# Order of the weight buffers in the first expert layer of a two-block model

### What does this kernel compute?

```python
def hier_moe(xt, wg, bg, we, be, w1, w3, w2):      # 4 groups of 8 experts, top 2 within the best group
    ...
    def expert_block(args):
        xb, e = args
        hb = jax.nn.silu(xb @ w1[e]) * (xb @ w3[e])     # 1024 -> 512
        return hb @ w2[e]                               # 512 -> 1024
    ypad = lax.map(expert_block, (xpad.reshape(n_blocks, MOE_BLOCK, D), block_e))
    y = ypad.reshape(-1, D)[dest] * weights[order][:, None].astype(xt.dtype)
    return jnp.zeros_like(xt).at[tok].add(y)
```

### What was edited?

A turn of the weight stream becomes a cycle of eight experts: 48 tiles, three laps over sixteen homes in plain order (home = tile modulo 16). The loops of SyncE, TensorE and ScalarE have four cycles, each with two of the old turns in it; VectorE and GpSimd keep eight turns. The tiles loaded ahead of the loop are 10, 11, 13, 14, 15 and 12 in place of 10, 11, 21, 22, 23 and 20. The returned rows go to homes 0 to 3 (RING slots 2 to 5) in place of MORE and RING slots 0 and 1.

```diff
-        BACK = [MORE[:].rearrange("p (a n) -> p a n", n=D), RING[:, 0:2, :].rearrange("p s (b n) -> p (s b) n", n=D)]
+        BACK = [RING[:, s:s + 2, :].rearrange("p s (b n) -> p (s b) n", n=D) for s in (2, 4)]
...
+        cycles, per_cycle = turns // 2, 8
...
             n = PARTS * e + part
-            return (n, 0) if n < 12 else (n - 12, 1) if n < 20 else (n - 8, 0)
+            return n % SPOTS, n // SPOTS
...
-        def laps(n):
-            return 2 if n < 4 * PARTS - SPOTS else 1
+        laps = per_cycle * PARTS // SPOTS
+
+        def freed(n, cycle, lap):
+
+            return used[numbers[n]].sem, used[numbers[n]].at(cycle * laps + lap)
...
-                    for n in (10, 11, 0, 1):
-                        pool.wait_ge(used[n].sem, used[n].at(turns * r + turns))
+                    for n in range(4):
+                        pool.wait_ge(*freed(n, cycles * r + cycles, 0))
...
-                parts = [(e, part) for e in range(4) for part in range(PARTS)]
-                for n in (10, 11, 21, 22, 23):
-                    load(0, *parts[n])
+                parts = [(e, part) for e in range(per_cycle) for part in range(PARTS)]
+                for n in (10, 11, 13, 14, 15):
+                    load(*parts[n])
                 sp.wait_ge(sig("rows_kept").sem, sig("rows_kept").at(16 * nt))
                 sp.wait_ge(sig("gathered").sem, sig("gathered").at(2))
-                for n in (20, *range(12, 20)):
-                    load(0, *parts[n])
+                for n in (12, *range(SPOTS, per_cycle * PARTS)):
+                    load(*parts[n])
...
-                    with sp.Fori(first, turns) as i:
+                    with sp.Fori(first, cycles) as h:
                         for e, part in parts:
                             n, lap = spot(e, part)
-                            sp.wait_ge(*freed(n, turns * r + i, lap))
-                            if n in (8, 9, 10, 11):
+                            sp.wait_ge(*freed(n, cycles * r + h, lap))
+                            if n < 4 and lap == 0:
                                 sp.wait_ge(sig("scattered").sem, sig("scattered").at(each_round * r))
-                            sp.dma_start(homes[n], weights[4 * i + e, part]).then_inc(loaded[numbers[n]].sem, 16)
+                            sp.dma_start(homes[n], weights[per_cycle * h + e, part]).then_inc(loaded[numbers[n]].sem, 16)
...
-                    with pe.Fori(0, turns) as i:
-                        turn = turns * r + i
-                        for b in range(2):
-                            g = 2 * turn + b
-                            hidden(turn, 2 * g, g, 2 * b, b)
...
+                    with pe.Fori(0, cycles) as h:
+                        cycle = cycles * r + h
+                        for u in range(2):
+                            i = 2 * h + u
+                            turn = turns * r + i
+                            for b in range(2):
+                                g = 2 * turn + b
+                                hidden(cycle, 2 * g, g, 4 * u + 2 * b, b)
...
```

More of the change, by code:

```diff
@@ L2149, in spot @@
             n = PARTS * e + part
-            return (n, 0) if n < 12 else (n - 12, 1) if n < 20 else (n - 8, 0)
+            return n % SPOTS, n // SPOTS
         def spot_tile(n, k, w):
             return homes[n].rearrange("p (k n) -> p k n", k=k)
-        def freed(n, turn, lap):
-            return used[numbers[n]].sem, used[numbers[n]].at(turn * laps(n) + lap)
-        def laps(n):
-            return 2 if n < 4 * PARTS - SPOTS else 1
+        laps = per_cycle * PARTS // SPOTS
+        def freed(n, cycle, lap):
+            return used[numbers[n]].sem, used[numbers[n]].at(cycle * laps + lap)
         fit = T // t
@@ L2220, in _, with load @@
                 join.sp(sp)
-                def load(turn, e, part):
+                def load(e, part):
                     n, lap = spot(e, part)
-                    if lap or not isinstance(turn, int):
-                        sp.wait_ge(*freed(n, turn, lap))
+                    if lap:
+                        sp.wait_ge(*freed(n, 0, lap))
                     elif n == 13:
@@ L2229, in load @@
                         sp.wait_ge(sig("token_flipped").sem, sig("token_flipped").at(nt))
-                    sp.dma_start(homes[n], weights[4 * (turn % turns) + e, part]).then_inc(loaded[numbers[n]].sem, 16)
-                parts = [(e, part) for e in range(4) for part in range(PARTS)]
-                for n in (10, 11, 21, 22, 23):
-                    load(0, *parts[n])
+                    sp.dma_start(homes[n], weights[e, part]).then_inc(loaded[numbers[n]].sem, 16)
+                parts = [(e, part) for e in range(per_cycle) for part in range(PARTS)]
+                for n in (10, 11, 13, 14, 15):
+                    load(*parts[n])
                 sp.wait_ge(sig("rows_kept").sem, sig("rows_kept").at(16 * nt))
                 sp.wait_ge(sig("gathered").sem, sig("gathered").at(2))
-                for n in (20, *range(12, 20)):
-                    load(0, *parts[n])
+                for n in (12, *range(SPOTS, per_cycle * PARTS)):
+                    load(*parts[n])
                 first, every = sp.alloc_register(f"first{moe}"), sp.alloc_register(f"every{moe}")
@@ L2305, in indices, with hidden @@
                     last.then_inc(sig("indices_made").sem, 1)
-                def hidden(turn, n, g, e, b):
+                def hidden(cycle, n, g, e, b):
                     pe.wait_ge(sig("expert_h").sem, sig("expert_h").at(n))
@@ L2316, in hidden @@
                             if k % 4 == 0:
-                                pe.wait_ge(loaded[s].sem, loaded[s].at(16 * (laps(n_) * turn + lap + 1)))
+                                pe.wait_ge(loaded[s].sem, loaded[s].at(16 * (laps * cycle + lap + 1)))
                             last = pe_.matmul(PB[m * CAP:(m + 1) * CAP, 0, :], XGT[:, b, k, slots_of(e % 2)],
@@ L2327, in turn_hidden, with outputs @@
                     last.then_inc(sig("h_flipped").sem, 1)
-                def outputs(turn, n, e):
+                def outputs(cycle, n, e):
                     pe.wait_ge(sig("h_copied").sem, sig("h_copied").at(n + 1))
@@ new lines, in _ @@
+                    with pe.Fori(0, cycles) as h:
[6 more added lines that the diff above has]
+                                hidden(cycle, 2 * g, g, 4 * u + 2 * b, b)
+                                indices(g + 2, turn)
+                                if b == 0:
+                                    scatter(r, i, turn, 0)
+                                turn_hidden(2 * g, 0)
+                                gather(g + 1, 0, 1 - b, turn)
+                                outputs(cycle, 2 * g, 4 * u + 2 * b)
+                                hidden(cycle, 2 * g + 1, g, 4 * u + 2 * b + 1, b)
+                                if b == 0:
+                                    scatter(r, i, turn, 1)
+                                turn_hidden(2 * g + 1, 1)
+                                gather(g + 1, 1, 1 - b, turn)
+                                if b == 1:
+                                    pe.wait_ge(sig("indexed").sem, sig("indexed").at(g + 2))
+                                    pe.wait_ge(sig("weighed").sem, sig("weighed").at(turn + 1))
+                                    for a in range(nt):
+                                        last = pe_.transpose(PB[:, 3, a * P:(a + 1) * P], SELW[:, a, :], IDENT)
+                                    last.then_inc(sig("pick_flipped").sem, 1)
+                                outputs(cycle, 2 * g + 1, 4 * u + 2 * b + 1)
@@ L2433, in gathered, with silu @@
                         .then_inc(sig("xg_copied").sem, 1)
-                def silu(turn, e):
+                def silu(cycle, e):
                     n, lap = spot(e, 3)
-                    act.wait_ge(*freed(n, turn, lap + 1))
+                    act.wait_ge(*freed(n, cycle, lap + 1))
                     act_.activation(HS[CAP:P, e % 2, :], PB[0:CAP, 0, :], ACT.Silu).then_inc(sig("expert_silu").sem, 1)
@@ L2443, in h_turned, with y_out @@
                         .then_inc(sig("h_copied").sem, 1)
-                def y_out(turn, b, e):
+                def y_out(cycle, b, e):
                     n, lap = spot(e, 5)
-                    act.wait_ge(*freed(n, turn, lap + 1))
+                    act.wait_ge(*freed(n, cycle, lap + 1))
                     for m in range(2):
@@ L2460, in _ @@
                 every = rounds(act)
[L2461 to L2479, removed]
+                with act.Fori(0, every) as r, act.Fori(0, cycles) as h:
+                    cycle = cycles * r + h
+                    for u in range(2):
+                        i = 2 * h + u
+                        turn = turns * r + i
+                        for b in range(2):
+                            g = 2 * turn + b
+                            silu(cycle, 4 * u + 2 * b)
+                            h_turned(2 * g, 0)
+                            gathered(g + 1, 1 - b, 0)
```

(12 more changed lines are left out.)

### Where does the old version spend its time?

One profiled execution on the slowest core, in us unless ns is written; L12 is line 12 of the kernel. 1 busy time (PEld: TensorE's weight loads), 2 busy tenths in 40 slices (PEclk: granted clock), 3 DMA queues, 4 the chain that ended last, 5 costly groups with the idle time before them and its releaser, 6 DMA issues. The chain is left out here.

```text
span 2847.5 us, 33878 instructions
## 1 busy us (share of the span) xinstructions
PE 2726.5 (96%) x12472; PEld 1548.7 (54%) x12472; DVE 1120.1 (39%) x2486; ACT 705.9 (25%) x1351; POOL 28.5 (1%) x34
## 2 busy tenths in 40 slices
PE   7999999999999998999989899999989999999998
PEld 3555544444477777888554533333357765444444
DVE  2432587770146665871431522212143332221122
ACT  2343200000055553000242322222132222222222
POOL 0000000000000000000000000000010000000000
PEclk9999999999999999999999999999999999999999
DMA  6132455552222212875104699999943347999995
GB/s 262 76 129 108 192 236 235 221 221 74 107 101 66 69 60 114 307 304 183 64 15 174 264 409 421 421 421 421 421 163 134 133 157 311 421 422 422 422 422 234
DMA packets 104133, 664.77 MB, mean 233 GB/s; under 512 B 12585, under 2 KB 21033, under 8 KB 27376
## 3 DMA queue, kind: packets, MB, share of 16 engines
q1 hardware_dynamic: 98720, 651.25, 57.4%
q0 software_dynamic: 3600, 6.07, 0.6%
q10 hardware_dynamic: 1728, 6.29, 0.6%
HBM read 663.27 MB, written 7.34 MB: 236 GB/s over the span
## 5 line engine op out<-in xcount | busy, mean ns | idle before, releaser
L693 PE MATMUL PB<-A,RING 128*128 128x256 f32 (+1 forms) x1440 | 454.6, 479 | 2.4 <-ACT A L564 2.4
L693 PEld LDWEIGHTS PB<-A,RING 128*128 128x128 f32 x1440 | 273.4, 190 | 184.1 <-issue 162.5
L441 DVE SCALAR_TENSOR_TENSOR WORK<-RING,MORE 128x1024 f32<-128x1024 f32 x288 | 335.5, 1220 | 19.8 <-ACT MORE L707 11.2
L504 PE MATMUL PB<-BIG,RING 128*128 (+2 forms) x928 | 310.7, 497 | 5.6 <-PEq L658 3.3
L504 PEld LDWEIGHTS PB<-BIG,RING 128*128 128x128 f32 x928 | 175.9, 190 | 139.4 <-issue 128.7
L2538 DVE TENSOR_TENSOR BIG<-BIG,PB 64x512 f32<-64x512 f32 x32 | 22.1, 689 | 355.4 <-ACT BIG L2438 355.4
L3035 DVE TENSOR_TENSOR BIG<-BIG,PB 64x512 f32<-64x512 f32 x32 | 22.1, 690 | 348.9 <-ACT BIG L2953 348.9
L579 DVE SCALAR_TENSOR_TENSOR X<-PB,MODS,X 128x256 f32<-128x256 f32 x72 | 32.4, 479 | 298.0 <-PE PB L533 297.2
L712 ACT ACTIVATE RS<-PB 128x512 f32<-128x512 f32 (+1 forms) x44 | 21.6, 491 | 414.9 <-PE PB L693 414.9
L2318 PE MATMUL PB<-RING,BIG 128*64 128x512 f32 x512 | 116.0, 593 | 1.9 <-DMA RING<-moe_w 1.4
L2853 PE MATMUL PB<-RING,BIG 128*64 128x512 f32 x512 | 112.6, 592 | 0.0
(11 more groups left out here) (472 smaller groups left out, 4085.3 us busy)
## 6 DMA issues: line engine op xcount, KB each, us to landing
RING<-moe_w SPq DMA_DIRECT2D x160, 1024.0 KB, 13.5
RING<-ada_rows SPq DMA_DIRECT2D x72, 1024.0 KB, 6.8
RING<-ffn_w SPq DMA_DIRECT2D x66, 1024.0 KB, 4.8
SPARE<-moe_w SPq DMA_DIRECT2D x64, 1024.0 KB, 11.8
CST<-moe_w SPq DMA_DIRECT2D x32, 1024.0 KB, 11.2
RS<-moe_w SPq DMA_DIRECT2D x32, 1024.0 KB, 13.2
MORE<-moe_w SPq DMA_DIRECT2D x32, 1024.0 KB, 16.1
A<-moe_w SPq DMA_DIRECT2D x32, 1024.0 KB, 20.0
```

What stands on the lines that cost most here:

```text
L441: dve_.scalar_tensor_tensor(out=JUNK[:, n % 4, :], in0=RING[:, s, b * D:(b + 1) * D], scalar=1.0, in1=WIDE[:, side // 2, w, :], op0=ALU.mu ...
L504: last = pe_.matmul(PB[:, m, 0:tp], tile(s, 2, D)[:, r, m * P:(m + 1) * P], src(2 * i + r), start=first and r == 0, stop=False)
L693: last = pe_.matmul(PB[:, 2 * s + j, x], tile(s, KD, P, j * KD * P)[:, k, :], A[:, k, x], start=k == 0, stop=k == KD - 1)
```

### How long did it take before?

| | before |
|---|---|
| time, median of 3 | 2849.95 us (2846.91 to 2850.66) |
| span of the profiled execution | 2847.5 us |
| PE busy | 2726.5 us (96%) |
| DVE busy | 1120.1 us (39%) |
| ACT busy | 705.9 us (25%) |
| q1 (weights and most other loads) | 651.25 MB |
| all HBM traffic | 663.27 MB read, 7.34 MB written |
| granted TensorE clock, mean | 0.995 |

### What was predicted before the run?

The first expert layer was taken to start bound by TensorE and end bound by the weight stream. Filling the idle stretch gave 2849.95 - 8.7 = 2841.2 us, nothing counted at the end; 8 times in 10 between 2837.5 and 2846.5.

### Faster or slower?

The kernel needs nearly the same time, 0.23% less.

The changed kernel takes 2843.43 us (median of 16 runs, 2839.14 to 2846.20) against 2849.94 us (16 runs): 6.5 us less. The ratio is 0.9977 with a 95% interval of 0.9970 to 0.9984, which is 4.6 to 8.6 us. The profiled execution spans 2840.8 us (2847.5 before).

A forecast was written before the change was run, and what follows sets the result against it.

The forecast's parts named there:

- TensorE bounds the first turns and the stream the last ones: First expert layer: TensorE's turns take 58.8 us at first, 61.9 us in the last four, so early stream loss is paid late.
- the 12.5 us of waiting: Last four turns of the first expert layer before the change: TensorE waits 4 x 3.1 = 12.5 us for weights.
- 8.7 us of idle time: DMA engines after the second filling of homes 6 and 7: idle 5.0 + 3.7 us, all to be gained.
- 3.8 us of waiting left: Last turns of the first expert layer: of 12.5 us waiting for weights, TensorE should keep about 3.8.
- faster by over 0.2%: Whole kernel: the outcome given a chance of 0.78, against 0.18 within 0.2% and 0.04 slower.
- nothing would stop the queue in the new order: Weight queue: homes 8 and 9 are refilled as the second expert frees them, leaving the stream 8.7 us ahead for good.
- Depth as the cause: Follow-up rival, whole stream: sixteen tiles of lead instead of twelve absorb late waits; 2842 to 2845 us with early idle restored.
- The end: Last turn: returned rows wait for tiles at the same place and bytes are the same, so nothing was counted.
- The way to the other side: Doubled loop body: instruction fetch stalls TensorE, say 3 us for each of four bodies, giving 2853 us; slower had chance 0.04.

### Why was the prediction right, with one term too large?

**The main cause.** The change fills a hole of about 9 us in the weight stream of the first expert layer, at the second expert of its first turn, a stretch in which the DMA engines stood idle. The layer ends bound by that stream, so the time comes back there. Filling the hole made the kernel 6.5 us faster (2849.94 to 2843.43 us). With a single wait that puts the hole back, all else of the new order kept, the kernel took 2849.75 us: the gain is gone.

**What bounds the layer.** The forecast said that TensorE bounds the first turns and the stream the last ones, so that lost stream time is paid late. This held. The time of a turn is read between the transposes that TensorE runs once in each. Turns take 58.7 to 58.8 us while tiles are ahead. Before, the four last turns took 61.9 us on average; after, only the last two are slow (62.0 and 61.2). With 8% of the stream's bytes left out every turn took 58.7 to 58.8 us in both kernels, and the distance of the two kernels over seven turns shrank from 7.4 to 0.6 us. So the idle hole has a price only because the stream is last at the end. The kernel before went from 424.3 to 411.8 us over these turns, and this confirms the 12.5 us of waiting that the forecast read there.

The DMA engines are full (share 1.01) in every 60 us from 1660 to 2020 us in both kernels, in the early turns too. There TensorE lives on tiles loaded ahead, and it uses up a turn's tiles in 58.8 us, faster than the stream brings them (a turn took up to 63.4 us once TensorE had to wait for it). The hole shortens this lead, and the turn in which the lead runs out comes earlier: with the hole it is the fifth, without it the seventh, with a hole 8.0 us longer the third.

The Trainium skill, page "Perfetto Trace Analysis", section "Optimization Strategy", says that a kernel can have several regimes in which the most contended engine changes over time. The trace agrees in TensorE's turns, with the switch at the fifth turn before (after 1834 us) and at the seventh after (after 1952 us); in the busy shares no switch is seen, as the DMA engines are full in both regimes.

**Why the hole was there.** The queue issues in order. With eight of the sixteen buffers (homes 0 to 7) filled twice a turn and homes 8 to 15 once, its next tile wanted home 0, still in use, while homes 8 to 11 came free. The pause between two issues was 15.6 us and is 3.1 us with the homes in plain order.

**The size.** The forecast counted 8.7 us of idle time, all of it gained, and 3.8 us of waiting left. The trace shows 7.4 us gained over seven turns, and 416.9 - 411.2 = 5.7 us left against the same kernel with the lighter stream; the median shows 6.5 us, within 4.6 to 8.6, which leaves the time 2.2 us above the forecast. The forecast's "faster by over 0.2%" came true narrowly: the gain is 0.23%, between 0.16% and 0.30%. The mis-sized step is that nothing would stop the queue in the new order. Homes 10 and 11 hold the second expert's w2 tiles, which are used last, so the queue paused again from 1627.8 to 1634.3 us, and from 1635 to 1640 us the DMA engines moved 295 GB/s instead of 421: 126 x 5 / 421 = 1.5 us of the 8.7 were not won, and 7.2 were. The bytes of the first 60 us say the same, 3.0 MB more or 7.1 us. That this pause causes the dip is read from the trace; no run isolated it.

**Depth as the cause.** Sixteen tiles of lead in place of twelve could also have absorbed the late waits. It did not: with the depth kept and the hole back the time was that of before, and with a hole 8.0 us longer it was 2861.71 us. That longer hole cost 9.7 us over the seven turns of its one profile, and 1.6 us of this stay unexplained.

**The end.** The forecast counted nothing there, because the returned rows would wait for tiles at the same place of the last turn. The stretch behind the transposes of the last turn is indeed 765.5 and 765.4 us, and the fetches of the returned rows begin 12.7 us ahead of them in both kernels. But they do not wait for tiles there: the first one follows 0.30 us behind GpSimd's fetch of token rows. That the end stayed the same is owed to the second part of the change. With the rows sent back to their old buffers, which in the new order are used by later tiles, the fetches began 7.3 us later and the kernel took 2847.59 us. This costs 3.1 us of the gain by the ratios, whose intervals overlap, and 5.5 us in the profile, where the way from those transposes to the layer's closing matmuls grew from 21.0 to 26.5 us. The order of the homes brings the gain, and the new place of the rows keeps it.

**The way to the other side.** A loop body twice as long might have stalled TensorE at each pass. With the light stream, turns of the changed kernel take 58.84 us with a return to the loop's start in them and 58.68 without, turns of the kernel before 58.83 or 58.84, each with one. So the long body costs nothing and saves 0.6 us over the seven turns, all that is left between the two kernels there. Instruction fetch on its largest queue went from 56 to 58 packets.

### What carries over to other kernels?

Find the place where an in-order queue waits for one buffer while others are free, and refill buffers in the order in which they are freed. Such a hole early in a stream is worth about its length if the stream is the bound at the end, and nothing if it is not; compare the period of the consumer's loop in its first turns and in its last ones, and take the difference, summed, as the most that can be gained (12.5 us here, and a lighter stream did win 12.5 us there). When the order of buffers changes, whatever borrows some of them at the end must be moved to those that come free at the old time.

### What did the runs show of the hardware?

The DMA engines moved 420 to 422 GB/s in every window of 60 us from 1660 to 2020 us, nearly all of it weights on their way into SBUF.

With the returned rows in their old buffers TensorE waited 4.66 us, behind a stretch that was already half idle (2.12 of 5 us busy, from 2080 to 2085 us). It then ran with a granted clock of 0.54 for 3 us, and its matmuls took nearly twice as long (1.92 us for two of 512 columns in place of 1.02). In the changed kernel, with a wait of 0.98 us at the same place, the clock stayed at 1.00. The Trainium skill, page "TensorE: Matmul & The Clock Gate", part 1, says that the clock is set by how busy TensorE has been of late; these two runs agree. So a short wait can cost more than its length: here 3.7 us of wait were followed by some 1.7 us of slower matmuls.
